# Mixture-of-experts blocks: gate and up in one product of two column groups each, down by output columns, and a scatter in four row groups

## The chip, the cores and the metric

One core of a Trainium2 chip. The metric is the device time of one execution in microseconds; a kernel's time is the median of several runs. Before the change it is 1415.79 us, the median of three runs from 1414.69 to 1415.9.

## What is computed

One layer of a streaming encoder for 256 tokens of 2048 features, in float32: an input projection, two groups of attention heads, an output projection with a LayerNorm, and then a mixture of experts with a second LayerNorm. The change is in the experts alone. There are 32 of them, in 4 groups; each token goes to two experts of one group:

```
gate = one_hot(group) * softmax over the two best experts * group probability
for gi in range(N_GROUPS):
    h = silu(einsum('td,edf->tef', xt, w_gate[gi])) * einsum('td,edf->tef', xt, w_up[gi])
    y = y + einsum('tef,efd->td', h * gate[:, gi, :, None], w_down[gi])
x = layer_norm(ALPHA * x + y, ln2_g, ln2_b)
```

An expert has a gate matrix and an up matrix of 2048 x 512 and a down matrix of 512 x 2048, each 4 MB. All 32 experts together are 403 MB, which are read from HBM once.

## The kernel before, in words

The engines run their own programs and meet at semaphores. Up to some 400 us from the start the kernel does the projections, the attention and the routing. The routing leaves two tables in `blocks`: how many blocks of 32 tokens each expert has (at least one), and how many blocks stand before it. Then all engines go through the experts 0 to 31 in order, and in each through its blocks. n counts the blocks of all experts.

The weights go through a ring of four slots of 4 MB. In order of use they are gate 0, up 0, down 0, gate 1 and so on, and each takes the slot of the one four places earlier. SyncE (SP) issues all of these loads from one queue, in that order (`later_expert`, L402 to L412). Before it issues the up load of expert e it waits until the gate product of expert e-1 has ended for all its blocks (`gate_filled`, L409), before the down load until the up product has ended (`up_filled`, L411), and before a gate load until the down product of expert e-2 has ended (`y_filled`, L406). The first four loads are issued before the routing is known.

A block on TensorE (L1170 to L1230) goes through these steps. The gathered tokens stand turned in `xeT`, in four quarters of the features.
- Gate, and then up (L1174 to L1184): each takes 16 matmuls of 128 x 32 by 128 x 512. The four quarters of the features go to four column groups, so a PSUM bank holds four partial sums, in the partitions of the four groups. Each product first waits for the landing of its own weights.
- Fold (`folded`, L1186 to L1192): the bank, copied to SBUF by ScalarE (gate, L661) or VectorE (up, L910), is multiplied by a constant of four stacked identities, which adds the four partial sums and turns the result. Four matmuls with 32 moving columns each. The gate's fold comes right after the up product; up's fold follows after the next two steps.
- `select` (L1141) gathers the tokens of the next block; the transposes and sums of L1199 to L1206 turn the placement of this block's tokens (`place`, made by GpSimd, to `placeT`). `turn_selected` (L1149) turns the gathered tokens.
- ScalarE and VectorE make h = silu(gate) x up (L663, L913 to L917, L924) meanwhile.
- Down (L1213 to L1217): 16 matmuls of 128 x 32 by 128 x 512. The four chunks of the hidden features go to four column groups, and the four parts of 512 output columns to banks 4 to 7. Each part, when it is done, is evicted by ScalarE, times the token's gate, as a rounded high half (`ye_hi`, L669), and by VectorE as the low half that is left (`ye_lo`, L931), while the next part runs.
- Scatter (L1221 to L1230): for each part of the columns and each of the two tiles of 128 tokens, two matmuls of 128 x 128 by 128 x 512 with `placeT`, for the high and the low half. They also add the four partial sums of down. VectorE adds each part (two banks) to `acc` (L937). The next block's gate product waits for the first of these four sums (L1178).

Of the kernel before, what the change touches and what calls it, by code (L numbers as in the profile page):

```python
# [22 lines left out]
P = 128  # L23
# [59 lines left out]
def build(nc, x, w_in, rel_bias_a, sinks_b, gain_a, gain_b, w_out, ln1_g, ln1_b, w_group, b_group,  # L83
# [12 lines left out]
    with ctx:  # L96
# [35 lines left out]
        fold = sb("fold", [P, BLOCK])  # L132
# [30 lines left out]
        gu = reg_q[:, 1024:2048].rearrange("p (m f) -> p m f", m=2)  # L163
        gu_turned = reg_q[:, 1024:2048].rearrange("p (u c m) -> p u m c", u=2, c=FC)

        ye_hi = reg_q_r[:, 2048:4096]
        ye_lo = reg_v_r[:, 2048:4096]
# [75 lines left out]
        gate_sb = sem("gate_sb")  # L243
        up_sb = sem("up_sb")
        gateT_filled = sem("gateT_filled")
        upT_filled = sem("upT_filled")
# [6 lines left out]
        gate_filled = sem("gate_filled")  # L253
        up_filled = sem("up_filled")
# [23 lines left out]
        S_BANK, T_BANK, O_BANK = (2, 3, 0), (6, 4), (7, 5)  # L278

# [49 lines left out]
        silu = wk[:, 128:384].rearrange("p (s n) -> p s n", n=FC * BLOCK)  # L329
# [40 lines left out]
        def _(sp):  # L370
# [142 lines left out]
        def _(act):  # L513
# [135 lines left out]
            a.mul(reg_x[:, :], reg_x[:, :], ALPHA).then_inc(sum_added, 4)  # L649
# [28 lines left out]
        def _(dve):  # L678
# [10 lines left out]
            step(v.tensor_tensor(fold[:, :], ident[:, 0:BLOCK], ident[:, BLOCK:2 * BLOCK], ALU.add))  # L689
            step(v.tensor_tensor(fold[:, :], fold[:, :], ident[:, 2 * BLOCK:3 * BLOCK], ALU.add))  # L690
            v.tensor_tensor(fold[:, :], fold[:, :], ident[:, 3 * BLOCK:4 * BLOCK], ALU.add).then_inc(fold_ready, 1)
# [211 lines left out]
            dve.wait_ge(sum_added, 4)  # L903
            with dve.Fori(0, EXPERTS) as e:
                nb = dve.value_load(blocks[0:1, bass.ds(e, 1)], min_val=1, max_val=BLOCKS)
                g0 = dve.value_load(blocks[0:1, bass.ds(e + EXPERTS, 1)], min_val=0, max_val=64)
                with dve.Fori(0, nb) as b:
                    n = g0 + b
                    dve.wait_ge(up_filled, n + 1)
                    v.tensor_copy(gu_turned[:, 1], ps[:, 1, :].rearrange("p (m c) -> p m c", c=FC)).then_inc(up_sb, 1)  # L910

                    dve.wait_ge(exp_ready, n + 1)
                    v.tensor_scalar(silu[:, 0, :], silu[:, 0, :], 1.0, None, ALU.add).then_inc(silu_step, 1)  # L913
                    dve.wait_ge(silu_step, n * 3 + 1)
                    v.reciprocal(silu[:, 0, :], silu[:, 0, :]).then_inc(silu_step, 1)
                    dve.wait_ge(silu_step, n * 3 + 2)
                    v.tensor_tensor(silu[:, 1, :], ps[:, 4, 0:P], silu[:, 0, :], ALU.mult).then_inc(silu_step, 1)  # L917
# [5 lines left out]
                    dve.wait_ge(upT_filled, n + 1)  # L923
                    v.tensor_tensor(hT, ps[:, 5, 0:P].rearrange("p (c n) -> p c n", n=BLOCK),  # L924
# [25 lines left out]
        def _(pe):  # L950
# [213 lines left out]
            with pe.Fori(0, EXPERTS // 4) as i:  # L1164
                for s in range(4):
# [4 lines left out]
                    with pe.Fori(0, nb) as b:  # L1170
# [82 lines left out]
```

## Time and profile before

| | |
|---|---|
| median of three runs | 1415.79 us |
| the profiled execution | 1414.01 us |
| its span, from the first to the last instruction | 1412.3 us |
| TensorE busy | 1180.2 us, 84% |
| VectorE busy | 664.3 us, 47% |
| ScalarE busy | 366.1 us, 26% |
| moved by DMA | 473.02 MB, 335 GB/s over the span |
| mean granted clock of TensorE | 0.926 |

The shares of the table are means over stages with different limits. The slices and windows below show them by stage. In the chain of waits, an entry "DMA" runs from the issue of a load to its landing, and so has in it the time in which the load stood behind others. A merged row of a timeline has a count (x64); a float32 matmul is recorded as two, so the 32 matmuls of gate and up are x64.

### The profile page before, as it was taken

What the parts mean: (1) busy time and instruction counts of PE and PEld (TensorE: products, weight loads), DVE (VectorE), ACT (ScalarE), POOL (GpSimd) and SP (SyncE); (2) the same over time, 40 slices, a digit from 0 to 9 for tenths busy, and PEclk for the clock granted to TensorE, in tenths of its full rate; (3) what the DMA queues carried; (4) which work ended last, traced back from release to release, by engine and by line L of the source; (5) the groups of instructions that cost most, each with busy time, mean ns of one, the idle gap of its engine ahead of it and who ended that gap; (6) DMA issues with size and microseconds to landing.
All of it is one profiled execution on the core that took longest, in us unless ns stands there. A gap on an engine that the chain in (4) does not pass through costs nothing.

```text
span 1412.3 us, 22232 instructions
## 1 busy us (share of the span) xinstructions
PE 1180.2 (84%) x8251; PEld 701.3 (50%) x8252; DVE 664.3 (47%) x1068; ACT 366.1 (26%) x598; POOL 120.0 (8%) x325
## 2 busy tenths in 40 slices
PE   7999999989959899987998768777687777787683
PEld 7998998878823444443443323333233323333231
DVE  6544435765263555553644433453334433444337
ACT  5433325783041222221212111111111111121111
POOL 2000000100001111110111000110001000010000
PEclk9999999999979999999998998999889898999887
DMA  9755553145566987798499999999999999999993
GB/s 352 234 188 191 181 185 119 61 180 179 238 268 291 423 358 326 299 434 368 200 437 432 431 431 431 431 431 432 432 432 432 432 434 433 432 431 431 431 431 119
DMA packets 49811, 473.02 MB, mean 335 GB/s; under 512 B 7344, under 2 KB 7408, under 8 KB 36720
## 3 DMA queue, kind: packets, MB, share of 16 engines
q1 hardware_dynamic: 42960, 461.43, 78.8%
q10 hardware_dynamic: 5664, 6.90, 1.5%
q0 software_dynamic: 1152, 4.19, 0.9%
q8 instruction: 25, 0.41, 0.1%
q14 instruction: 10, 0.08, 0.0%
HBM read 470.11 MB, written 2.15 MB: 334 GB/s over the span
## 4 chain that ended last, share of the span: by engine, by line
PE 54%; DMA 41%; DVE 3%; issue 1%; ACT 1%; SPq 0%; DVEq 0%; ACTq 0%; POOL 0%; POOLq 0%
DMA ring<-in_w_up 23%; DMA ring<-in_w_gate 17%; PE ps L1181 12%; PE ps L966 7%; PE ps L967 7%; PE ps L968 7%; PE ps L1215 5%; PE ps L1145 3%; PE ps L1190 3%; PE ps L1226 2%; PE ps L1228 2%; PE ps L1038 1%; PE ps L1045 1%; PE ps L1037 1%; PE ps L957 1%
## 5 line engine op out<-in xcount | busy, mean ns | idle before, releaser
L1181 PE MATMUL ps<-ring,reg_q 128*32 128x512 f32 x2368 | 323.1, 698 | 171.8 <-DMA ring<-in_w_up 138.3
L1181 PEld LDWEIGHTS ps<-ring,reg_q 128*32 128x32 f32 x2368 | 80.8, 125 | 393.8 <-issue 190.8
L910 DVE COPY reg_q<-ps 128x512 f32<-128x512 f32 x37 | 38.6, 1043 | 417.0 <-PE ps L1181 417.0
L937 DVE TENSOR_TENSOR reg_x<-ps,reg_x 128x1024 f32<-128x1024 f32 x148 | 170.5, 1215 | 0.0
L705 DVE TENSOR_TENSOR ring_r<-ring,ring_r 128x2048 fp32r<-128x2048 f32 x52 | 117.8, 2290 | 98.6 <-ACT ring_r L535 98.5
L1215 PE MATMUL ps<-ring,work 128*32 128x512 f32 x1184 | 136.4, 601 | 4.9 <-DMA ring<-in_w_down 2.2
L931 DVE SCALAR_TENSOR_TENSOR reg_v_r<-ps,small,reg_q_r 128x512 fp32r<-128x512 f32 x148 | 111.2, 751 | 59.8 <-ACT reg_q_r L669 48.0
L535 ACT CAST ring_r<-ring 128x2048 fp32r<-128x2048 f32 x52 | 98.6, 1917 | 134.8 <-DMA ring<-in_w_in 83.9
L669 ACT ACTIVATE reg_q_r<-ps,small 128x512 fp32r<-128x512 f32 x148 | 101.8, 688 | 120.5 <-PE ps L1215 120.5
L1226 PE MATMUL ps<-reg_q_r,w_route_r 128*128 128x512 f32 x296 | 119.7, 405 | 0.0
L966 PE MATMUL ps<-reg_t_r,ring_r 128*128 128x256 f32 x416 | 118.0, 284 | 0.0
L967 PE MATMUL ps<-reg_x_r,ring_r 128*128 128x256 f32 x416 | 117.7, 283 | 0.0
L968 PE MATMUL ps<-reg_t_r,ring_r 128*128 128x256 f32 x416 | 117.7, 283 | 0.0
L1228 PE MATMUL ps<-reg_v_r,w_route_r 128*128 128x512 f32 x296 | 115.7, 391 | 0.0
L661 ACT COPY reg_q<-ps 128x512 f32<-128x512 f32 x37 | 38.7, 1047 | 289.4 <-PE ps L1181 289.4
L663 ACT ACTIVATE work<-ps 128x128 f32<-128x128 f32 x37 | 10.3, 278 | 317.6 <-PE ps L1190 317.6
L1190 PEld LDWEIGHTS ps<-fold,reg_q 128*128 128x128 f32 x592 | 71.8, 191 | 32.4 <-issue 32.4
L967 PEld LDWEIGHTS ps<-reg_x_r,ring_r 128*128 128x128 f32 x416 | 80.0, 192 | 0.0
L966 PEld LDWEIGHTS ps<-reg_t_r,ring_r 128*128 128x128 f32 x416 | 80.0, 192 | 0.1
L968 PEld LDWEIGHTS ps<-reg_t_r,ring_r 128*128 128x128 f32 x416 | 79.9, 192 | 0.0
L1190 PE MATMUL ps<-fold,reg_q 128*128 128x32 f32 x592 | 79.0, 277 | 0.0
L1215 PEld LDWEIGHTS ps<-ring,work 128*32 128x32 f32 x1184 | 41.6, 110 | 74.8 <-issue 71.6
(197 smaller groups left out, 1406.1 us busy)
## 6 DMA issues: line engine op xcount, KB each, us to landing
ring<-in_w_gate SPq DMA_DIRECT2D x32, 4096.0 KB, 33.4
ring<-in_w_up SPq DMA_DIRECT2D x32, 4096.0 KB, 34.9
ring<-in_w_down SPq DMA_DIRECT2D x32, 4096.0 KB, 32.6
ring<-in_w_in SPq DMA_DIRECT2D x36, 1024.0 KB, 5.2
ring<-in_w_out SPq DMA_DIRECT2D x16, 1024.0 KB, 5.0
reg_v<-ext_dram POOLq DMA_DIRECT2D x8, 512.0 KB, 4.0
reg_x<-in_x SPq DMA_DIRECT2D x2, 1024.0 KB, 8.3
reg_x<-in_x ACTq DMA_DIRECT2D x1, 2048.0 KB, 7.8
```

Of the source, the lines that this page charges most:

```text
L669: a.activation(ye_hi[:, j * 512:(j + 1) * 512], ps[:, 4 + j, :], ACT.Copy, scale=slot_gate).then_inc(ye_hi_ready, 1)
L705: v.tensor_tensor(lo_part(k, q), raw_part(k, q), hi_part(k, q).bitcast(f32), ALU.subtract).then_inc(part_split, 1)
L931: v.scalar_tensor_tensor(out=ye_lo[:, cols], in0=ps[:, 4 + j, :], scalar=slot_gate, in1=ye_hi[:, cols].bitcast(f32), op0=ALU.mult, op1=ALU ...
L937: v.tensor_tensor(z, ps[:, 2 * j:2 * j + 2, :], z, ALU.add).then_inc(sum_added, 1)
L966: p.matmul(out_, fh, mh, start=first, stop=False)
L967: p.matmul(out_, fh, ml, start=False, stop=False)
L968: return p.matmul(out_, fl, mh, start=False, stop=last)
L1181: ins = p.matmul(ps[q * BLOCK:(q + 1) * BLOCK, m, :], xeT[:, c, q * BLOCK:(q + 1) * BLOCK], w[:, q * 4 + c, :], start=c == 0, stop=c == 3)
L1190: ins = p.matmul(ps[:, 4 + m, c * BLOCK:(c + 1) * BLOCK], gu[:, m, c * P:(c + 1) * P], fold[:, :], start=True, stop=True)
L1215: ins = p.matmul(ps[q * BLOCK:(q + 1) * BLOCK, 4 + j, :], hT[:, q, :], wd[:, q, j * 512:(j + 1) * 512], start=True, stop=True)
L1226: p.matmul(ps[:, 2 * j + t, :], placeT[:, t, :], ye_hi[:, j * 512:(j + 1) * 512], start=True, stop=False)
L1228: ins = p.matmul(ps[:, 2 * j + t, :], placeT[:, t, :], ye_lo[:, j * 512:(j + 1) * 512], start=False, stop=True)
```

## The change

Gate and up become one product into one bank (bank 0). The features are halved and not quartered: the two halves of gate take column groups 0 and 1, those of up groups 2 and 3. The product starts when both weights have landed. It ends with one semaphore, `gu_filled`, on which SP waits before it issues the next expert's up load and, right after that, its down load. ScalarE makes one copy of the bank. The fold constant adds two partial sums and not four, and keeps gate and up apart, in 64 columns; four folds are left, all ahead of `select`. VectorE no longer copies.

Down now puts its four parts of 512 output columns into the four column groups of one bank (bank 6) and adds up the four chunks of the hidden features there. So one eviction on ScalarE and one on VectorE, of 128 x 512, take the place of four each.

The scatter takes 32 rows of `placeT` and of the evicted halves per matmul, one row group for each part of the columns, and writes the four parts of one tile of tokens to four banks. It goes by tiles: tile 0 high, tile 0 low, tile 1 high, tile 1 low. VectorE adds in three pieces: 512 columns of tile 0, its other 1536, and all 2048 of tile 1; the next block's product waits for the first.

```diff
-        fold = sb("fold", [P, BLOCK])
+        fold = sb("fold", [P, 2 * BLOCK])
...
-        gu = reg_q[:, 1024:2048].rearrange("p (m f) -> p m f", m=2)
-        gu_turned = reg_q[:, 1024:2048].rearrange("p (u c m) -> p u m c", u=2, c=FC)
+        gu = reg_q[:, 1024:1536]
+        gu_turned = gu.rearrange("p (c m) -> p m c", c=FC)
...
+        Y_BANK = 6
+        SUM_PARTS = ((0, 0, 1), (0, 1, 4), (1, 0, 4))
...
+        guT = ps[:, 4, 0:2 * FC * BLOCK].rearrange("p (c m n) -> p m c n", c=FC, m=2)
...
-                    sp.wait_ge(y_filled, ends * 4)
+                    sp.wait_ge(y_filled, ends)
                     expert_unit(e, s, 0)
                 ends = sp.value_load(blocks[0:1, bass.ds(e + EXPERTS, 1)], min_val=1, max_val=64)
-                sp.wait_ge(gate_filled, ends)
+                sp.wait_ge(gu_filled, ends)
                 expert_unit(e, s, 1)
-                sp.wait_ge(up_filled, ends)
                 expert_unit(e, s, 2)
...
-                    act.wait_ge(gate_filled, n + 1)
-                    a.copy(gu_turned[:, 0], ps[:, 0, :].rearrange("p (m c) -> p m c", c=FC)).then_inc(gate_sb, 1)
-                    act.wait_ge(gateT_filled, n + 1)
-                    a.activation(silu[:, 0, :], ps[:, 4, 0:P], ACT.Exp, scale=-1.0).then_inc(exp_ready, 1)
+                    act.wait_ge(gu_filled, n + 1)
+                    a.copy(gu_turned, ps[:, 0, :].rearrange("p (m c) -> p m c", c=FC)).then_inc(gu_sb, 1)
+                    act.wait_ge(guT_filled, n + 1)
+                    a.activation(silu[:, 0], guT[:, 0], ACT.Exp, scale=-1.0).then_inc(exp_ready, 1)
...
-                    for j in range(4):
-                        act.wait_ge(y_filled, n * 4 + (j + 1))
-                        a.activation(ye_hi[:, j * 512:(j + 1) * 512], ps[:, 4 + j, :], ACT.Copy, scale=slot_gate
-                                     ).then_inc(ye_hi_ready, 1)
+                    act.wait_ge(y_filled, n + 1)
+                    a.activation(ye_hi, ps[:, Y_BANK, :], ACT.Copy, scale=slot_gate).then_inc(ye_hi_ready, 1)
...
-                    dve.wait_ge(up_filled, n + 1)
-                    v.tensor_copy(gu_turned[:, 1], ps[:, 1, :].rearrange("p (m c) -> p m c", c=FC)).then_inc(up_sb, 1)
...
-                    for j in range(4):
-                        dve.wait_ge(ye_hi_ready, n * 4 + (j + 1))
-                        cols = slice(j * 512, (j + 1) * 512)
-                        v.scalar_tensor_tensor(out=ye_lo[:, cols], in0=ps[:, 4 + j, :], scalar=slot_gate,
-                                               in1=ye_hi[:, cols].bitcast(f32), op0=ALU.mult, op1=ALU.subtract
-                                               ).then_inc(ye_split, 1)
-                    for j in range(4):
-                        dve.wait_ge(sum_filled, n * 4 + (j + 1))
-                        z = acc[:, :, j * 512:(j + 1) * 512]
-                        v.tensor_tensor(z, ps[:, 2 * j:2 * j + 2, :], z, ALU.add).then_inc(sum_added, 1)
-                    dve.wait_ge(sum_added, n * 4 + 8)
+                    dve.wait_ge(ye_hi_ready, n + 1)
+                    v.scalar_tensor_tensor(out=ye_lo, in0=ps[:, Y_BANK, :], scalar=slot_gate,
+                                           in1=ye_hi.bitcast(f32), op0=ALU.mult, op1=ALU.subtract
+                                           ).then_inc(ye_split, 1)
+                    for t, j0, j1 in SUM_PARTS:
+                        dve.wait_ge(sum_filled, n * 2 + (t + 1))
+                        z = acc[:, t, j0 * 512:j1 * 512].rearrange("p (j f) -> p j f", f=512)
+                        v.tensor_tensor(z, ps[:, 4 * t + j0:4 * t + j1, :], z, ALU.add).then_inc(sum_added, 1)
+                    dve.wait_ge(sum_added, n * 3 + 6)
...
-                        for m, w, filled in ((0, wg, gate_filled), (1, wu, up_filled)):
+                        for m in range(2):
                             pe.wait_ge(landed[moe_slot(s, m)], moe_landed(i, s, m))
-                            if m == 0:
-                                pe.wait_ge(xeT_ready, n + 1)
-                                pe.wait_ge(sum_added, n * 4 + 1)
-                            for c in range(4):
-                                for q in range(QUARTERS):
-                                    ins = p.matmul(ps[q * BLOCK:(q + 1) * BLOCK, m, :],
-                                                   xeT[:, c, q * BLOCK:(q + 1) * BLOCK], w[:, q * 4 + c, :],
-                                                   start=c == 0, stop=c == 3)
-                            ins.then_inc(filled, 1)
...
-                        pe.wait_ge(sum_added, n * 4 + 4)
-                        folded(0, gate_sb, gateT_filled)
+                        pe.wait_ge(xeT_ready, n + 1)
+                        pe.wait_ge(sum_added, n * 3 + 1)
+                        for c in range(KC // 2):
+                            for m, w in ((0, wg), (1, wu)):
+                                for half in range(2):
+                                    k = half * (KC // 2) + c
+                                    g = 2 * m + half
+                                    ins = p.matmul(ps[g * BLOCK:(g + 1) * BLOCK, 0, :],
+                                                   xeT[:, k % 4, k // 4 * BLOCK:(k // 4 + 1) * BLOCK], w[:, k, :],
+                                                   start=c == 0, stop=c == KC // 2 - 1)
+                        ins.then_inc(gu_filled, 1)
+                        pe.wait_ge(sum_added, n * 3 + 3)
+                        pe.wait_ge(gu_sb, n + 1)
+                        for c in range(FC):
+                            ins = p.matmul(ps[:, 4, c * 2 * BLOCK:(c + 1) * 2 * BLOCK], gu[:, c * P:(c + 1) * P],
+                                           fold[:, :], start=True, stop=True)
+                        ins.then_inc(guT_filled, 1)
...
-                        folded(1, up_sb, upT_filled)
...
-                        for j in range(4):
-                            for q in range(FC):
-                                ins = p.matmul(ps[q * BLOCK:(q + 1) * BLOCK, 4 + j, :], hT[:, q, :],
-                                               wd[:, q, j * 512:(j + 1) * 512], start=True, stop=True)
-                            ins.then_inc(y_filled, 1)
+                        for q in range(FC):
+                            for j in range(4):
+                                ins = p.matmul(ps[j * BLOCK:(j + 1) * BLOCK, Y_BANK, :], hT[:, q, :],
+                                               wd[:, q, j * 512:(j + 1) * 512], start=q == 0, stop=q == FC - 1)
+                        ins.then_inc(y_filled, 1)
...
+                        pe.wait_ge(xeT_ready, n + 2)
+                        pe.wait_ge(ye_hi_ready, n + 1)
+                        def scatter(t, y, first):
+                            for j in range(4):
+                                rows = slice(j * BLOCK, (j + 1) * BLOCK)
+                                ins = p.matmul(ps[:, 4 * t + j, :], placeT[rows, t, :], y[rows, :],
+                                               start=first, stop=not first)
+                            return ins
+                        scatter(0, ye_hi, True)
+                        pe.wait_ge(ye_split, n + 1)
+                        scatter(0, ye_lo, False).then_inc(sum_filled, 1)
+                        scatter(1, ye_hi, True)
+                        scatter(1, ye_lo, False).then_inc(sum_filled, 1)
```

## Rows read from the trace of the kernel before

**Rows 1.** The page, GB/s moved in 40 equal slices of the span.
```profile
GB/s 352 234 188 191 181 185 119 61 180 179 238 268 291 423 358 326 299 434 368 200 437 432 431 431 431 431 431 432 432 432 432 432 434 433 432 431 431 431 431 119
```
**Rows 2.** Windows: stretch, length, busy us per engine (count), granted clock, DMA share, GB/s.
```profile
495.00:613.00 118.00, 117.28 (x932) 56.27 (x928) 69.50 (x97) 28.30 (x42) 16.71 (x42) 1.00 0.81 342
...
688.50:1371.00 682.50, 524.28 (x3698) 231.03 (x3690) 276.45 (x384) 112.55 (x169) 65.81 (x164) 0.90 1.00 431
```
**Rows 3.** Chain that ended last, in order of time: start, length, what.
```profile
428.70 8.77 PE ps L1181 x64
...
453.63 23.25 DMA ring<-in_w_up
...
616.02 31.45 DMA ring<-in_w_up
...
1370.99 5.39 PE ps L1181 x32
```
**Rows 4.** Timeline of SP: start, length of the issue, what is loaded.
```profile
367.55 0.35 SPq L394 DMA_DIRECT2D ring<-in_w_gate  x1
367.94 0.43 SPq L394 DMA_DIRECT2D ring<-in_w_up  x1
...
434.10 0.33 SPq L394 DMA_DIRECT2D ring<-in_w_up  x1
...
576.91 0.33 SPq L394 DMA_DIRECT2D ring<-in_w_up  x1
...
688.54 0.33 SPq L394 DMA_DIRECT2D ring<-in_w_up  x1
691.97 0.33 SPq L394 DMA_DIRECT2D ring<-in_w_down  x1
```
**Rows 5.** The ring's tile, the two loads issued from 367.5 to 368.2.
```profile
DMA to landing us min/median/max: 12.1/16.8/21.4
```
**Rows 6.** Timeline of one block of the early stretch: start, length, what, [idle before].
```profile
494.68 7.07 PE L1181 MATMUL ps<-ring,reg_q 128*32 128x512 f32 x64
...
501.68 0.97 PEld L1190 LDWEIGHTS ps<-fold,reg_q 128*128 128x128 f32 x8 [0.84 <-issue]
501.68 1.08 PE L1190 MATMUL ps<-fold,reg_q 128*128 128x32 f32 x8
...
501.82 1.04 DVE L910 COPY reg_q<-ps 128x512 f32<-128x512 f32 x1 [4.88 <-PE ps L1181]
...
504.82 0.50 PE L1204 MATMUL ps<-ones,place 128*128 128x1 f32 x4
...
505.44 0.42 DVE L920 TENSOR_SCALAR w_route_r<-ps 128x256 fp32r<-128x256 f32 x1
...
506.35 0.29 DVE L924 TENSOR_TENSOR work<-ps,work 128x128 f32<-128x128 f32 x1 [0.50 <-PE ps L1190]
...
506.79 3.64 PE L1215 MATMUL ps<-ring,work 128*32 128x512 f32 x32
...
510.36 0.50 PE L1226 MATMUL ps<-reg_q_r,w_route_r 128*128 128x512 f32 x1
...
513.91 0.39 PE L1228 MATMUL ps<-reg_v_r,w_route_r 128*128 128x512 f32 x1
514.23 0.16 PEld L1181 LDWEIGHTS ps<-ring,reg_q 128*32 128x32 f32 x8 [0.35 <-DVE reg_x L937]
```
**Rows 7.** Groups of instructions of the expert stage: count, busy us, mean ns, idle before.
```profile
L931 DVE SCALAR_TENSOR_TENSOR reg_v_r<-ps,small,reg_q_r 128x512 fp32r<-128x512 f32 x148 | 111.2, 751 | 59.8 <-ACT reg_q_r L669 48.0
L669 ACT ACTIVATE reg_q_r<-ps,small 128x512 fp32r<-128x512 f32 x148 | 101.8, 688 | 120.5 <-PE ps L1215 120.5
```
**Rows 8.** Timeline of the last block: down, and the last four sums.
```profile
1381.41 3.64 PE L1215 MATMUL ps<-ring,work 128*32 128x512 f32 x32
...
1386.50 4.61 DVE L937 TENSOR_TENSOR reg_x<-ps,reg_x 128x1024 f32<-128x1024 f32 x4
```
**Rows 9.** Windows, as rows 2: the start of the last up product.
```profile
1370.90:1374.50 3.60, 3.51 (x20) 0.87 (x24) 0.00 (x0) 0.00 (x0) 0.00 (x0) 0.50 1.01 437
```

More of the change, by code:

```diff
@@ L162, in build @@
         xeT = reg_q[:, 512:1024].rearrange("p (c n) -> p c n", n=P)
-        gu = reg_q[:, 1024:2048].rearrange("p (m f) -> p m f", m=2)
-        gu_turned = reg_q[:, 1024:2048].rearrange("p (u c m) -> p u m c", u=2, c=FC)
-        ye_hi = reg_q_r[:, 2048:4096]
-        ye_lo = reg_v_r[:, 2048:4096]
+        gu = reg_q[:, 1024:1536]
+        gu_turned = gu.rearrange("p (c m) -> p m c", c=FC)
+        ye_hi = reg_q_r[:, 2048:2560]
+        ye_lo = reg_v_r[:, 2048:2560]
         slot_gate = small[:, 56:57]
@@ L242, in build @@
         xeT_ready = sem("xeT_ready")
[L243 to L246, printed above, removed]
+        gu_sb = sem("gu_sb")
+        guT_filled = sem("guT_filled")
         exp_ready = sem("exp_ready")
@@ L252, in build @@
         sum_added = sem("sum_added")
-        gate_filled = sem("gate_filled")
-        up_filled = sem("up_filled")
+        gu_filled = sem("gu_filled")
         silu_step = sem("silu_step")
@@ L328, in build @@
         hT = wk[:, 0:128].rearrange("p (c n) -> p c n", n=BLOCK)
-        silu = wk[:, 128:384].rearrange("p (s n) -> p s n", n=FC * BLOCK)
+        silu = wk[:, 128:384].rearrange("p (s c n) -> p s c n", s=2, n=BLOCK)
+        guT = ps[:, 4, 0:2 * FC * BLOCK].rearrange("p (c m n) -> p m c n", c=FC, m=2)
         assert 3 * FC * BLOCK <= before_ranks
@@ L648, in _ @@
             act.wait_ge(x1p_ready, 1)
-            a.mul(reg_x[:, :], reg_x[:, :], ALPHA).then_inc(sum_added, 4)
+            a.mul(reg_x[:, :], reg_x[:, :], ALPHA).then_inc(sum_added, 3)
             act.wait_ge(blocks_ready, 1)
@@ L688, in _ @@
             dve.wait_ge(consts_made, 1)
-            step(v.tensor_tensor(fold[:, :], ident[:, 0:BLOCK], ident[:, BLOCK:2 * BLOCK], ALU.add))
-            step(v.tensor_tensor(fold[:, :], fold[:, :], ident[:, 2 * BLOCK:3 * BLOCK], ALU.add))
-            v.tensor_tensor(fold[:, :], fold[:, :], ident[:, 3 * BLOCK:4 * BLOCK], ALU.add).then_inc(fold_ready, 1)
+            halves = ident[:, :].rearrange("p (m h n) -> p m h n", m=2, h=2)
+            v.tensor_tensor(fold[:, :].rearrange("p (m n) -> p m n", m=2), halves[:, :, 0, :], halves[:, :, 1, :], ALU.add
+                            ).then_inc(fold_ready, 1)
             def x_lo(fills):
@@ L902, in _ @@
             v.tensor_copy(xeT, ps[:, 3, :].rearrange("p (c n) -> p c n", n=P)).then_inc(xeT_ready, 1)
-            dve.wait_ge(sum_added, 4)
+            dve.wait_ge(sum_added, 3)
             with dve.Fori(0, EXPERTS) as e:
@@ L1186, in folded @@
-                        def folded(m, in_sb, filled):
-                            pe.wait_ge(in_sb, n + 1)
-                            for c in range(FC):
-                                ins = p.matmul(ps[:, 4 + m, c * BLOCK:(c + 1) * BLOCK], gu[:, m, c * P:(c + 1) * P],
-                                               fold[:, :], start=True, stop=True)
-                            ins.then_inc(filled, 1)
-                        pe.wait_ge(sum_added, n * 4 + 4)
-                        folded(0, gate_sb, gateT_filled)
+                        pe.wait_ge(xeT_ready, n + 1)
@@ L1211, in _ @@
                         pe.wait_ge(h_ready, n + 1)
-                        for j in range(4):
-                            for q in range(FC):
-                                ins = p.matmul(ps[q * BLOCK:(q + 1) * BLOCK, 4 + j, :], hT[:, q, :],
-                                               wd[:, q, j * 512:(j + 1) * 512], start=True, stop=True)
-                            ins.then_inc(y_filled, 1)
-                        pe.wait_ge(placeT_ready, n + 1)
-                        for j in range(4):
-                            if j == 1:
-                                pe.wait_ge(xeT_ready, n + 2)
-                            pe.wait_ge(ye_split, n * 4 + (j + 1))
-                            for t in range(TILES):
-                                p.matmul(ps[:, 2 * j + t, :], placeT[:, t, :], ye_hi[:, j * 512:(j + 1) * 512],
-                                         start=True, stop=False)
-                                ins = p.matmul(ps[:, 2 * j + t, :], placeT[:, t, :], ye_lo[:, j * 512:(j + 1) * 512],
-                                               start=False, stop=True)
-                            ins.then_inc(sum_filled, 1)
+                        for q in range(FC):
+                            for j in range(4):
+                                ins = p.matmul(ps[j * BLOCK:(j + 1) * BLOCK, Y_BANK, :], hT[:, q, :],
+                                               wd[:, q, j * 512:(j + 1) * 512], start=q == 0, stop=q == FC - 1)
```

10 lines of the change are left out of this document (4 added, 6 removed).

## The prediction

> **What bounds the kernel now.** I read the page's slices first: the last nineteen all move about 431 GB/s, while the earlier ones are uneven [rows 1]. The windows say the same of the expert stage. From 688.5 to 1371 us loads run at 431 GB/s and TensorE is busy for 524 of 682 us. From 495 to 613 us TensorE is busy for 117.3 of 118 us and the loads reach only 342 GB/s [rows 2]. So the late stretch waits for weights and an early one waits for TensorE. A load is 4.19 MB: 431 GB/s make 9.7 us each, and 682.5 us hold 70 of them.
>
> How loads queue comes next. Gate and up of expert 0 were issued 0.39 us apart [rows 4] and landed 12.1 and 21.4 us after issue [rows 5]. So a load into an empty queue takes 12.1 us, and each one behind it 9.7 more, in order of issue. They do not share.
>
> The chain in order of time [rows 3], with SP's issues [rows 4], then gives the path. I call expert e's loads Ge, Ue, De. There are 37 blocks (148/4, [rows 7]) for 32 experts; from the spacing of issues experts 2, 3 and 4 have two blocks, expert 7 three, all others one.
> 1. Block 0 starts at 428.70. Its gate product frees a slot and U1 goes out at 434.10 into an empty queue. U1, D1, G2, U2 follow each other, and U2 lands at 453.63+23.25 = 476.88.
> 2. TensorE sets the pace from there: 5.4 of up, 12.5 of the rest of the block, four blocks of 19.55, then a gate product of 3.6: 99.7 us, and U5 goes out at 576.91, 100.0 after. The queue was empty again.
> 3. Seven loads (12.1+6x9.7 = 70.4) bring U7 at 616.02+31.45 = 647.47.
> 4. TensorE: up, rest, one block, gate (41.0), and U8 goes out at 688.54, again into an empty queue.
> 5. U8 to U31, 70 loads (12.1+69x9.7 = 681), end with U31's landing just ahead of up's start at 1370.99.
> 6. The tail after U31: up 5.39, down at 1381.41, last sum at 1386.50+4.61 = 1391.11 [rows 8], then the norm and the store.
>
> **The change, part by part.** *Gate and up together.* The 64 recorded matmuls keep their shape and their four column groups, so 7.07 us warm [rows 6] and 8.77 after an idle stretch [rows 3] stay. What moves is their ends. SP's wait (L409) for the gate's end becomes one for both ends. Behind it on SP stand U and D of the next expert, and the next G. Gate to up is 691.97-688.54 = 3.4 us [rows 4], so each U that went into an empty queue, U1, U5 and U8, goes out 3.4 later: **3 x 3.4 on the path**. In the saturated stretch this costs nothing. U(e+1) then goes out about 8.9 us after Ue lands, while De and G(e+1), 19.4 us of transfer, are still to come. That cover is gone exactly where the path has its three empty queues.
>
> The other side of it: TensorE now waits for U before it starts the gate. Three times on the path (U2, U7, U31) the gate was done while U was on its way, and up alone followed: 5.39 for U31, and nearly that for the other two. TensorE sat idle ahead of it, and the granted clock of 1370.9 to 1374.5 is 0.50, that is 1.2 of 2.4 GHz [rows 9]. Now both follow the landing. I take block 0, which also starts after an idle stretch: 8.77. So **3 x (8.77-5.39) = 3 x 3.4**.
>
> *One copy, four folds.* The gate's copy used to run beside the up product; now TensorE waits for the one copy. By the copy of the same size it is 1.04 us [rows 6], with two handoffs 1.2 to 1.3. The folds start at 8.3 after the block's start, not at 7.0. Four folds of 64 columns are costed as the four of 32 [rows 6]: eight weight loads take 0.97 of their 1.08 us. Bounds: 1.0 (loads set it) to 2.0 (columns set it). The other four folds (0.9 us) go away, but they stood where TensorE would otherwise wait. Select and place end 505.32-501.68 = 3.64 after the folds' start, so at 11.95. VectorE then turns the placement (ends 0.54 later), multiplies h (0.29), and down starts 0.15 after that. Down is at 12.95, before at 506.79-494.68 = 12.11 [rows 6]: **+0.85 per block**. The exponential's chain on VectorE (1.6 us) hides under select and place.
>
> *Down by output columns.* 32 recorded matmuls in four column groups as before: 3.64 [rows 6]; accumulation over q is taken as free. Three evictions on ScalarE and three on VectorE go, but the one of each is no longer hidden under the next part of down: 0.69, then 0.75 [rows 7], then handoffs, before the low half can be scattered: 1.65 after down.
>
> *Scatter.* No row of this trace has four row groups. If they run side by side, as four column groups do in down (0.11 us a matmul, [rows 6]), a pass of four takes one matmul's 0.40. If not, 4 x 0.24 (510.36 to 513.91 is 15 steps, [rows 6]), 0.95. I take side by side, the row that packs. The first sum, 512 columns, is bounded by a quarter of all four (1.15) and by the eviction of that size (0.75). I take 0.75. The next block's start then lags VectorE by 0.35 [rows 6]. The block: 12.95+3.64+1.65+0.40+0.75+0.35 = 19.75. Before: 514.23-494.68 = 19.55. **+0.2 per block**, seven such block ends on the path: 1.4. One row speaks of a floor: a new expert's U lands 7.1+12.1 = 19.2 after the block before starts, just under 19.75, so no new wait, but a shorter block would gain at most 0.5 there.
>
> *The tail* has no next block to hide the sums. Down starts +0.85. From down to the last sum it was 1391.11-1381.41 = 9.70; now 3.64+1.65+0.40+0.1+4.61 = 10.4: +0.7.
>
> *At nothing:* the fold constant made in one VectorE step instead of three (long before use), the fewer semaphores, POOL (its wait on the placed turn gets 1.3 later, under 2 us of work follow and select needs them a block on), ScalarE and VectorE queues (all behind the later wait depends on it).
>
> **Sum:** 6 x 3.4 = 20.4, +1.4, +0.85, +0.7 = 23.4 us. The profiled execution took 1414.0 (span 1412.3), so 1437.4. The median of the runs is 1.8 above it: **1439 us**.
>
> **The rivals.**
> *A. Row groups don't overlap.* Low half of the first tile ends at 19.5, eight more matmuls take 1.9, the block becomes 21.6: +2.0 over 19.55, not +0.2. Seven times 1.8 more, and about 1 in the tail: 1453. For it: no row shows row groups. Against: column groups overlap fully.
> *B. The clock falls between blocks.* Between down and the next start TensorE now has three short waits (0.8 to 1.1 us) with little work between. A cold start costs 8.77-7.07 = 1.7 us [rows 3, 6]; at the five blocks that start warm on the path, and in parts of the others, 8 to 12 us: 1449. Against: today's 495 to 613 has full clock [rows 2], though with hardly a gap. The Trainium skill (TensorE: Matmul & The Clock Gate, A second HAM failure mode) says that short idles between groups of matmuls can make the clock fall again and again. By that rule B's time would hold; today's trace can't show it, as it has no such gaps.
> *C. The saved TensorE work counts in full (the other side).* Place: the end of each block. Four folds less (0.9) and 16 scatter passes at 0.06 instead of 0.24 (2.8) are 3.7 us a block. If the waits for copy and evictions cost nothing, the five free block ends and the tail gain 3.7 each and the two that are followed by a fresh U 0.3: 22.8 against 20.4, so 1413.4, no change. It decides above 3.3 us a block. Against: TensorE runs in order, and ScalarE and VectorE need 0.69+0.75 between down and scatter. The Trainium skill (TensorE: Matmul & The Clock Gate, Part 3: Packing small matmuls) states 3.07x for four row tiles of 512 columns. By that figure the scatter's 3.7 us would be about 1.2, an estimate that leads to C only if nothing waits in between.
> *D. The four groups don't run side by side* (gate and up read two slots): gate and up would take 14 us, the early stretch 60 us more. Against: the groups are the same four.
>
> **How the numbers follow.** Forecast 0.68 (own range 1434 to 1445: three cold starts at 1.3 to 3 us extra, handoffs, folds up to 2.0). A 0.09, B 0.13, C 0.05, D 0.02, something else 0.03. The range 1433 to 1452 takes in the forecast, B and most mixtures with A. A measurement of this kernel can tell about 0.2%, 2.8 us, from no change. Slower by more: 0.94. Within: 0.04 (most of C). Faster: 0.02.
>
> **What the profile would show.** U1 at 437.5, U5 near 588, U8 near 707, U31 landing near 1389: these prove the late release. The gate and up product at 8 to 9 us after each late landing and 7.1 otherwise; an idle gap of 1.2 to 1.3 before the folds; four scatter matmuls starting within 0.1 us (if 0.24 apart, A); a granted clock of 1.00 in the early stretch (if not, B). I would be wrong if U8 went out before 700, or if blocks in the early stretch took under 19 or over 20.5 us.

## The result, and the profile after

The changed kernel takes **1446.7 us** (median of four runs, 1443.2 to 1448.2), the kernel before 1415.4 beside it: a ratio of 1.0221 (95%: 1.0208 to 1.0234), slower by 31.3 us. The forecast was 1439 with a range of its own of 1434 to 1445; the time lies above that, and inside the wider range of 1433 to 1452 that took in rival B. The profiled execution took 1448.23 us with a span of 1446.5, so 34.2 us of span are to be found.

First the page of the kernel after: busy time by engine, then the granted clock and the GB/s in 40 slices.

```profile
PE 1074.8 (74%) x7955; PEld 593.4 (41%) x7956; DVE 538.2 (37%) x881; ACT 288.9 (20%) x487; POOL 119.3 (8%) x325
...
PEclk9999999989968899988998887788778887888786
...
GB/s 353 240 175 199 180 178 107 45 204 146 316 178 347 352 348 300 246 430 417 58 435 435 432 430 429 434 435 432 428 430 435 432 431 429 433 435 432 430 400 87
```

The long run of slices at some 430 GB/s has the same level as before [rows 1]; it starts and ends later. Slice 20 shows 58 GB/s where the kernel before had 200: a longer hole ahead of the last stretch.

The windows say it by stretch: the TensorE-paced one, the load-paced one, and the first 3.4 us of two gate and up products (length, busy us per engine with the count, granted clock, DMA share, GB/s).

```profile
495.00:613.00 118.00, 98.12 (x820) 36.31 (x816) 47.89 (x65) 14.14 (x22) 16.61 (x42) 0.94 0.67 284
717.00:1399.00 682.00, 435.98 (x3440) 156.46 (x3440) 194.86 (x264) 61.67 (x96) 65.42 (x164) 0.83 1.00 431
523.90:527.30 3.40, 2.82 (x16) 0.80 (x20) 3.34 (x2) 0.00 (x0) 0.00 (x0) 0.50 0.91 395
588.80:592.20 3.40, 3.40 (x24) 0.85 (x20) 3.30 (x2) 0.00 (x0) 0.00 (x0) 0.50 0.00 0
```

Against [rows 2], TensorE is busy for 98.1 of the 118 us, not 117.3, and its granted clock there is 0.94, not 1.00. The two small windows show where the 0.06 sits: the two products that start there, blocks 4 and 7, begin at 0.50, which is 1.2 of 2.4 GHz. A product that begins so is called cold here, one at 1.00 warm. In the late stretch 88 us of TensorE's busy time are gone (524 before) and loads still run at 431: that saving bought nothing.

The chain that ended last, in order of time (start, length, what), which answers to [rows 3]:

```profile
430.26 9.53 PE ps L1175 x64
...
439.81 13.61 DMA ring<-in_w_up
...
463.45 19.14 DMA ring<-in_w_up
...
482.94 8.80 PE ps L1175 x64
...
504.02 7.12 PE ps L1175 x64
...
524.48 8.51 PE ps L1175 x64
...
545.28 7.12 PE ps L1175 x64
552.42 12.34 DMA ring<-in_w_up
564.76 1.42 issue
566.17 9.84 PE ps L1175 x64
...
588.30 8.81 PE ps L1175 x64
...
648.14 19.38 DMA ring<-in_w_up
667.86 8.50 PE ps L1175 x64
...
688.65 7.12 PE ps L1175 x64
...
708.06 8.81 PE ps L1175 x64
...
1379.33 20.09 DMA ring<-in_w_up
...
1399.77 9.47 PE ps L1175 x64
```

And the issues of U1, U5 and U8 in the timeline of SP, against [rows 4]:

```profile
439.81 0.33 SPq L396 DMA_DIRECT2D ring<-in_w_up  x1
...
597.13 0.33 SPq L396 DMA_DIRECT2D ring<-in_w_up  x1
...
716.89 0.33 SPq L396 DMA_DIRECT2D ring<-in_w_up  x1
```

With both kernels' chains laid side by side, the 34.2 us fall into these pieces (us):

| piece of the path | before | after | more | forecast |
|---|---|---|---|---|
| block 0 starts | 428.70 | 430.26 | 1.6 | 0 |
| block 0 to U1's issue | 5.40 | 9.55 | 4.15 | 3.4 |
| U1 issue to U2 landing | 42.8 | 42.8 | 0 | 0 |
| U2 landing to block 3 | 17.8 | 21.4 | 3.6 | 3.6 |
| blocks 3 to 7, four periods | 78.5 | 84.3 | 5.75 | 0.8 |
| block 7 to U5's issue | 3.7 | 8.8 | 5.1 | 3.4 |
| U5 issue to U7 landing | 70.6 | 70.4 | -0.2 | 0 |
| U7 landing to block 11 | 17.8 | 21.1 | 3.3 | 3.6 |
| block 11 | 19.56 | 19.41 | -0.15 | 0.2 |
| block 12 to U8's issue | 3.7 | 8.8 | 5.1 | 3.4 |
| U8 issue to U31 landing | 682.4 | 682.5 | 0.1 | 0 |
| U31 landing to the last sum | 20.2 | 25.9 | 5.75 | 4.95 |

The stretches of pure loading did not move at all, as forecast. The largest gap between forecast and result is the row with the four block periods. One such block, from its timeline (start, length, what, [idle before and what ended it]), against [rows 6]:

```profile
543.28 0.51 PE L1215 MATMUL ps<-reg_q_r,w_route_r 32*128 32x512 f32 x4 [0.95 <-ACT reg_q_r L669]
...
543.98 0.51 PE L1215 MATMUL ps<-reg_v_r,w_route_r 32*128 32x512 f32 x4 [0.19 <-DVE reg_v_r L923]
...
544.32 0.40 PE L1215 MATMUL ps<-reg_q_r,w_route_r 32*128 32x512 f32 x4
...
544.55 0.40 PE L1215 MATMUL ps<-reg_v_r,w_route_r 32*128 32x512 f32 x4
...
545.28 7.07 PE L1175 MATMUL ps<-ring,reg_q 128*32 128x512 f32 x64 [0.33 <-DVE reg_x L929]
...
552.42 1.02 ACT L662 COPY reg_q<-ps 128x512 f32<-128x512 f32 x1 [9.28 <-PE ps L1175]
...
553.59 1.08 PE L1182 MATMUL ps<-fold,reg_q 128*128 128x64 f32 x8 [1.24 <-ACT reg_q L662]
...
558.10 3.64 PE L1203 MATMUL ps<-ring,work 128*32 128x512 f32 x32 [0.22 <-DVE work L919]
...
566.17 9.79 PE L1175 MATMUL ps<-ring,reg_q 128*32 128x512 f32 x64 [1.82 <-issue]
```

The four row groups run side by side: the last two passes of four start 0.23 apart, where one matmul alone took 0.24 [rows 6]. The copy costs a wait of 1.24, the four folds 1.08. A warm block such as block 11 takes 19.41. But the next block, 566.17, starts not after 0.33 of waiting for VectorE but after 1.82 us that end with "issue", and its product then takes 9.79 instead of 7.07.

### The profile page after: what moved, and what is told of

It reads as the page before. It is cut to its first block, busy times and chain, and to the rows that moved or that the text cites. A ratio compares the mean times of both kernels' runs of the same rounds, so it can differ in the third digit from the quotient of the medians.

```text
span 1446.5 us, 21045 instructions
## 1 busy us (share of the span) xinstructions
PE 1074.8 (74%) x7955; PEld 593.4 (41%) x7956; DVE 538.2 (37%) x881; ACT 288.9 (20%) x487; POOL 119.3 (8%) x325
## 4 chain that ended last, share of the span: by engine, by line
PE 54%; DMA 38%; DVE 4%; issue 2%; ACT 2%; DVEq 0%; SPq 0%; ACTq 0%; POOL 0%; POOLq 0%
DMA ring<-in_w_up 37%; PE ps L1175 23%; PE ps L960 7%; PE ps L958 7%; PE ps L959 7%; PE ps L1203 2%; PE ps L1137 1%; PE ps L949 1%; PE ps L1037 1%; PE ps L1030 1%; PE ps L1029 1%; DMA reg_x<-in_x 1%; PE ps L1182 1%; DVE reg_x L929 1%; ACT reg_q L662 1%
## 5 line engine op out<-in xcount | busy, mean ns | idle before, releaser
L1175 PE MATMUL ps<-ring,reg_q 128*32 128x512 f32 x2368 | 329.3, 719 | 218.6 <-DMA ring<-in_w_up 209.2
L909 DVE TENSOR_SCALAR work<-work 128x128 f32<-128x128 f32 x37 | 8.4, 227 | 496.8 <-ACT work L664 496.8
L929 DVE TENSOR_TENSOR reg_x<-ps,reg_x 128x512 f32<-128x512 f32 (+2 forms) x111 | 168.4, 1573 | 22.7 <-PE ps L1215 22.7
L536 ACT CAST ring_r<-ring 128x2048 fp32r<-128x2048 f32 x52 | 98.5, 1910 | 134.8 <-DMA ring<-in_w_in 84.3
L923 DVE SCALAR_TENSOR_TENSOR reg_v_r<-ps,small,reg_q_r 128x512 fp32r<-128x512 f32 x37 | 27.8, 750 | 146.8 <-ACT reg_q_r L669 146.8
L1137 PE MATMUL ps<-reg_t,pick 128*32 128x512 f32 x608 | 74.8, 610 | 3.7 <-POOL pick L495 3.7
L1182 PE MATMUL ps<-fold,reg_q 128*128 128x64 f32 x296 | 39.8, 277 | 46.0 <-ACT reg_q L662 46.0
L499 POOL COPY pick_gate<-work 128x2 f32 x37 | 6.9, 185 | 782.9 <-PE ps L1193 782.9
L1182 PEld LDWEIGHTS ps<-fold,reg_q 128*128 128x128 f32 x296 | 35.8, 191 | 78.5 <-issue 78.5
L669 ACT ACTIVATE reg_q_r<-ps,small 128x512 fp32r<-128x512 f32 x37 | 25.4, 687 | 173.4 <-PE ps L1203 173.4
L1215 PE MATMUL ps<-reg_q_r,w_route_r 32*128 32x512 f32 x296 | 33.6, 439 | 35.2 <-ACT reg_q_r L669 35.2
## 6 DMA issues: line engine op xcount, KB each, us to landing
reg_v<-ext_dram POOLq DMA_DIRECT2D x8, 512.0 KB, 4.2
```

The costliest lines, as they stand in the source:

```text
L536: a.copy(hi_part(k, q), raw_part(k, q)).then_inc(part_hi, 1)
L929: v.tensor_tensor(z, ps[:, 4 * t + j0:4 * t + j1, :], z, ALU.add).then_inc(sum_added, 1)
L1137: ins = p.matmul(ps[q * BLOCK:(q + 1) * BLOCK, 2, :], pick[:, t, :], x1p[:, t, q * QD:(q + 1) * QD], start=t == 0, stop=t == TILES - 1)
L1175: ins = p.matmul(ps[g * BLOCK:(g + 1) * BLOCK, 0, :], xeT[:, k % 4, k // 4 * BLOCK:(k // 4 + 1) * BLOCK], w[:, k, :], start=c == 0, stop=c ...
L1182: ins = p.matmul(ps[:, 4, c * 2 * BLOCK:(c + 1) * 2 * BLOCK], gu[:, c * P:(c + 1) * P], fold[:, :], start=True, stop=True)
L1215: ins = p.matmul(ps[:, 4 * t + j, :], placeT[rows, t, :], y[rows, :], start=first, stop=not first)
```

## The experiments

**1 to 3. The two waits, each alone and together, on the kernel before.** First SP waits for up's end ahead of both loads:

```diff
-                sp.wait_ge(gate_filled, ends)
+                sp.wait_ge(up_filled, ends)
                 expert_unit(e, s, 1)
-                sp.wait_ge(up_filled, ends)
                 expert_unit(e, s, 2)
```


> The kernel before, with one change on SP: the next expert's up load waits for the end of the up product, not of the gate product, as in the changed kernel. Theory (late release into an empty queue): U1, U5 and U8 each go out 3.4 us later and all else follows, so 10.3 us over the kernel before, about 1425.7; U8 goes out near 699. Rival (the loads are saturated, a later release is hidden): within 1 us of the kernel before.

Measured: 1426.17 us (1425.7 to 1426.9) against 1415.57, 1.0076 (1.0059 to 1.0093): 10.6 us. The issues of U1, U5 and U8, in SP's timeline of this kernel:

```profile
439.02 0.33 SPq L394 DMA_DIRECT2D ring<-in_w_up  x1
...
585.48 0.33 SPq L394 DMA_DIRECT2D ring<-in_w_up  x1
...
700.52 0.33 SPq L394 DMA_DIRECT2D ring<-in_w_up  x1
```

The gate's lead of 3.4 us over up is lost three times. Of the 12.0 by which U8 goes out later, 0.8 is the start of block 0, at 429.51 here, and 0.7 its colder product (9.45 for 8.77); 10.5 are left for the three. Then, alone, the gate product that waits for up's weights too:

```diff
                             if m == 0:
+                                pe.wait_ge(landed[moe_slot(s, 1)], moe_landed(i, s, 1))
```


> The kernel before, with one change on TensorE: a block's gate product also waits for the landing of the up weights. Release of the slots and everything else as before. Theory (the gate product loses its cover): after U2, U7 and U31 gate and up both follow the landing, 8.8 in place of 5.4 us, three times 3.4, so 10.2 us over the kernel before, about 1425.6. Rival (TensorE has time to spare there): within 1 us of the kernel before.

Measured: 1427.28 us, 1.0081 (1.0065 to 1.0098): 11.7 us. And both edits:

> The kernel before with both of these changes. Theory: the two add up, 20.5 us over the kernel before, about 1436; what is then left of the 31 us of the changed kernel, some 11 us, belongs to the other parts (copy, scatter, clock, turnover). Rival (the two share one cause): clearly under the sum of the two single runs.

Measured: 1436.66 us (1435.3 to 1438.0), 1.0148 (1.0132 to 1.0165): 21.1 us. So two thirds of the loss comes with the two waits alone, with no matmul, copy, fold or scatter changed. The two are nearly a plain sum (10.6+11.7 = 22.3).

**4. The first half of the change alone:** gate and up side by side, one copy, four folds; down and scatter as before.

```diff
-                        folded(0, gate_sb, gateT_filled)
...
-                        folded(1, up_sb, upT_filled)
...
+                        pe.wait_ge(gu_sb, n + 1)
+                        for c in range(FC):
+                            ins = p.matmul(ps[:, 4, c * 2 * BLOCK:(c + 1) * 2 * BLOCK], gu[:, c * P:(c + 1) * P],
+                                           fold[:, :], start=True, stop=True)
+                        ins.then_inc(guT_filled, 1)
```


> The first half of the change alone: gate and up in one product, one copy, four folds ahead of select, one release for both slots; down, evictions, scatter and sums as in the kernel before. Theory: the late release and the landing wait of both (1436.7 in the run of those two alone), and 0.85 us a block for the bare copy at seven block ends and in the tail, 6.8: about 1443.5; starts that follow another block stay warm, since four groups of long scatter matmuls stand before them. Rival (the copy is made up for by the folds that go): 1437.

Measured: 1443.32 us (1441.1 to 1444.0), 1.0202 (1.0186 to 1.0218): 28.2 us. Over the two waits that is 6.7 us more; the forecast had eight times 0.85 = 6.8 for the bare copy. Warm blocks take 20.23 to 20.36 (19.55+0.85 = 20.40), but 20.78 from block 5 to block 6. The TensorE-paced stretch of this kernel, by the windows:

```profile
495.00:613.00 118.00, 109.03 (x848) 49.41 (x841) 59.41 (x84) 26.96 (x40) 15.73 (x41) 1.00 0.70 296
```

With the copy's wait in every block, the clock still stays at 1.00. So it isn't the copy by itself that brings the cold starts.

**5. The second half alone** (down by output columns, four-row-group scatter) on the kernel before.

```diff
-                        for j in range(4):
-                            for q in range(FC):
...
+                        for q in range(FC):
+                            for j in range(4):
...
-                            pe.wait_ge(ye_split, n * 4 + (j + 1))
+                        pe.wait_ge(ye_hi_ready, n + 1)
...
+                                ins = p.matmul(ps[:, 4 * t + j, :], placeT[rows, t, :], y[rows, :],
+                                               start=first, stop=not first)
```


> The kernel before with the other half of the change alone: down by output columns, one eviction each, the scatter in four row groups and the sums in three pieces; gate, up, folds and the release of slots as before. Theory 1 (the work saved counts, the clock stays up): a block that starts warm takes 18.7 us in place of 19.55, seven such ends gain 6 us on the path, the turnover to a new expert costs 1 us twice, the tail nothing: 1411 to 1413. Theory 2 (the clock falls in the waits at the block's end): some of the early blocks lose 1.4 to 2.7 us each as in the changed kernel, granted clock of 495 to 613 us under 0.97, and the time is 1416 to 1424.

Measured: 1416.63 us (1411.9 to 1421.2, ten runs), 1.0009 (0.9996 to 1.0023): no difference that can be told from noise, inside theory 2's 1416 to 1424 and above theory 1's 1411 to 1413. Its chain, and then its window, bear theory 2 out, with a granted clock of 0.96:

```profile
493.98 7.07 PE ps L1181 x64
...
513.59 7.07 PE ps L1181 x64
...
532.29 8.77 PE ps L1181 x64
...
554.02 9.88 PE ps L1181 x64
...
575.52 7.07 PE ps L1181 x64
```

```profile
495.00:613.00 118.00, 105.85 (x916) 43.23 (x908) 54.00 (x71) 15.85 (x24) 16.64 (x42) 0.96 0.79 334
```

Within an expert a warm block is 18.70 long (513.59 to 532.29), 0.85 shorter than before: a gain is there. From expert 2 to expert 3 (493.98 to 513.59) it is 19.61, and two products start cold, 1.7 and 2.8 long over 7.07. The gain is given back at once. The gate's copy runs beside the up product here as before, so the clock falls without the bare copy too.

**6 and 7. The clock.** Idle matmuls, by the kernel's own function that keeps the clock up, are put into the waits: in the changed kernel ahead of the copy's wait and behind down, in the second half alone behind down.

```diff
+                        keep_clock(5, 5)
                         pe.wait_ge(gu_sb, n + 1)
...
                         ins.then_inc(y_filled, 1)
+                        keep_clock(5, 4)
```


> The changed kernel with idle matmuls in two of TensorE's waits in each block: five of 128 x 128 after the gate and up product (while ScalarE copies, a wait of 1.24 us) and four after down (while ScalarE evicts, 0.95 us), into a bank that nothing reads. They compute nothing that is used. Theory (in the early blocks the clock falls because of the waits): granted clock from 495 to 613 us at 0.98 or more in place of 0.94, the starts of blocks 4, 6, 7 and 12 no longer cold, 5 to 8 us less than the changed kernel: 1439 to 1442. Rival (the low clock comes from what is between the waits, or from the landing waits alone): clock unchanged and 1446 to 1450.

> The second half of the change alone, with four idle matmuls of 128 x 128 after down, while ScalarE evicts. Theory (the clock takes back what the short scatter gives): the early blocks stay warm, 18.7 us each, 1410 to 1413, faster than the kernel before. Rival: the clock falls as without them, 1416 to 1419.

Measured: the changed kernel 1440.99 us (1440.1 to 1442.1), 1.0182 (1.0166 to 1.0197), 5.7 less than without them. The second half alone 1414.54 (1413.4 to 1416.5, eleven runs), 0.9997 (0.9988 to 1.0006), where 1410 to 1413 was expected. The windows, first of the changed kernel with idle matmuls:

```profile
495.00:613.00 118.00, 110.46 (x946) 48.57 (x942) 47.96 (x65) 14.30 (x22) 16.71 (x42) 0.97 0.71 300
```

then of the second half with them:

```profile
495.00:613.00 118.00, 110.54 (x988) 49.22 (x992) 58.41 (x75) 15.88 (x24) 16.63 (x42) 1.00 0.83 350
```

The granted clock rises from 0.94 to 0.97 and from 0.96 to 1.00. In the first, blocks 4, 7 and 12 now start warm and 6 still doesn't. In the second, filling the one wait behind down is enough to start every block of that stretch warm, and still nothing is gained that can be told from zero: its blocks are 18.70 within an expert but 19.60 to 20.04 where the expert changes. So there is a second cost beside the clock, and a third in the tail: in this trace U8 goes out at 686.17, 2.4 us earlier than before though block 0 starts 1.3 later, but then up after U31 takes 6.18 instead of 5.39 and down to the last sum 10.41 instead of 9.70, and the last sum ends only 0.6 earlier.

**8. The turn from one expert to the next.** On TensorE's sequencer a new expert begins with two reads from the table of blocks. In the changed kernel they take (source views of the two lines: count, ns min/median/max, first and last start):

```profile
L1159 PEldq TENSOR_LOAD <-blocks x32: 299/303/498, 428.1 to 1390.7; - x32
...
L1160 PEldq TENSOR_LOAD <-blocks x32: 296/302/321, 429.1 to 1391.5; - x32
```

Two more of the same kind are put ahead of them:

```diff
+                    for _ in range(2):
+                        pe.value_load(blocks[0:1, bass.ds(e, 1)], min_val=1, max_val=BLOCKS)
```


> The changed kernel with two more reads of the block table by TensorE's sequencer at the start of each expert, of a value that isn't used; the two that are there take 1.5 us from start to end. Theory (the turnover to a new expert is bare since the scatter is short): 1.5 us more at the two turnovers on the path (experts 2 to 3 and 3 to 4), 3 us over the changed kernel, about 1450. Rival (they are hidden behind the landing of U): within 1 us of it.

Measured: 1450.22 us (1449.5 to 1450.7), 1.0247 (1.0232 to 1.0263), 3.6 more than the changed kernel. The chain of this kernel, five block starts:

```profile
503.33 7.12 PE ps L1177 x64
...
525.10 9.47 PE ps L1177 x64
...
546.87 8.81 PE ps L1177 x64
...
570.77 8.81 PE ps L1177 x64
...
591.87 7.12 PE ps L1177 x64
```

From 503.33 to 525.10 are 21.77, before this edit 20.46. From 546.87 to 570.77 are 23.90, before 20.89, of which 1.7 is the product at 546.87 that is cold now. So each turn is 1.3 longer, 2.6 for the two on the path. What the sequencer does at the turn lies bare on the path of the changed kernel: two reads more lengthen it by their own 0.6 and as much again for what stands around them.

The sequencer's own times say the same. In the kernel before, the turn to expert 3 runs from 512.0 to 514.1, while the last scatter matmuls still start up to 513.91 [rows 6]. In the changed kernel it runs from 522.2 to 524.4, and no matmul starts between 522.69 and 524.48. Block 6 begins expert 4, where the outer loop over groups of four experts (L1156) steps as well (source views of 563.5 to 566.5, as above):

```profile
L1156 PEldq COMPARE_BRANCH  x1: 221/221/221, 563.8 to 563.8; - x1
...
L1160 PEldq TENSOR_LOAD <-blocks x1: 305/305/305, 565.0 to 565.0; - x1
```

That step, 563.7 to 564.1, comes ahead of the two reads and is about the 0.4 by which this turn is longer than the one at block 4. U4's landing at 564.76, which the chain names ahead of block 6, is not what held it: TensorE's sequencer was still ahead of its second read then.

**9 and 10. A version that might gain.** If late release costs 3.4 at each of three places, earlier release should gain there. On the kernel before, each load is cut into two halves of 2 MB, with release and landing by halves; then the same with the second half of the change and idle matmuls.

```diff
+                for m, half_done, done in ((1, gate_half, gate_filled), (2, up_half, up_filled)):
+                    sp.wait_ge(half_done, ends)
+                    expert_unit(e, s, m, (0,))
+                    sp.wait_ge(done, ends)
+                    expert_unit(e, s, m, (1,))
...
+                            for k in range(KC):
+                                if k == KC // 2:
+                                    pe.wait_ge(landed[moe_slot(s, m)], moe_landed(i, s, m))
```


> The kernel before with the opposite edit: each expert load in two DMAs of 2 MB, the 16 matmuls of gate and of up in an order that uses the first half of the weights first, and release and landing by halves (SP issues the first half of the next load when the first half of a slot has been read; TensorE starts on a landed half). Column groups and everything else as before. Theory (release into an empty queue and the wait for a landing set the path): U1, U5 and U8 go out 1.7 us earlier, 5 us; after U2 and U7 half of up is left, 3.6 us less each; the tail gains under 1 us, since down waits for D31. Together 13 us less: about 1402. Rival (the rows of 16 KB in place of 32 KB lower the rate of the saturated stretch): 1 per cent of rate is 7 us, so 1409 or more.

> The same with the second half of the change (down by output columns, scatter in four row groups) and its four idle matmuls after down. Theory: the early blocks are 0.85 us shorter, less what the bare turnover takes back, 0 to 3 us under the run with half loads alone: 1399 to 1402. Rival (the clock falls): 1403 to 1406.

Measured: 1418.99 us (1416.9 to 1420.7, ten runs), 1.0024 (1.0014 to 1.0033), where 1402 was expected; and 1414.96 (ten runs), 0.9996 (0.9987 to 1.0006), where 1399 to 1402 was. A window, a group of TensorE's waits (us, times, the longest), and one row of the timeline of the first:

```profile
688.50:1371.00 682.50, 548.25 (x3708) 234.19 (x3704) 276.26 (x384) 112.62 (x169) 65.49 (x164) 0.88 1.01 428
```

```profile
PE ps L1226 <- DMA ring<-in_w_down: 43.4, 21, 3.0
```

```profile
486.36 5.34 PE L1226 MATMUL ps<-ring,work 128*32 128x512 f32 x32 [2.75 <-DMA ring<-in_w_down]
```

Two things ate the gain. Halves run at 428 GB/s, not 431: over the 70 loads U8's issue to U31's landing grows from 682.4 to 687.8, 5.4 us. And where up ends sooner, down now waits for its own weights (43.4 us in 21 waits; in the kernel before 2.2 in 2), since D lands 9.7 after U however the halves are used. In the second kernel U8 goes out at 683.05, 5.5 earlier than before, so earlier release does gain ahead of the late stretch. No version that was run is measurably faster than the kernel before.

## Why the prediction was right, and where it was wrong

**The sign and the main term** held. The six times 3.4 = 20.4 for the two waits were measured by themselves as 21.1. The bare copy, 0.85 per block, was measured as 6.7 for eight. Up to there the sum was right to 1 us. That the whole came out inside the stated range is no merit of the rest of the sum: 1446.7 is nearer to rival B's 1449 than to 1439, and the range had been made wide enough for B.

**Side by side** held: no trace of rival A. The Trainium skill (TensorE: Matmul & The Clock Gate, Part 3: Packing small matmuls) states that matmuls in different row groups overlap, and the trace agrees, with 0.23 us for a pass of four.

**C's mechanism was right, its price wrong.** TensorE's saving does shorten the block: 0.85 in the second half alone, and some 0.9 from 20.3 to 19.41 in the whole change. From the end of down to the next start were 3.80 us [rows 6] and are 2.95 (1.65 to the low half, 1.30 from there), so the waits for the two evictions and the first sum stand where the scatter's matmuls stood. It did not decide.

**The step that failed** is the block end, "19.75 ... seven such block ends on the path: 1.4". By the forecast's own terms the second half should have made each block 0.65 shorter than with the first half alone (0.2 against 0.85), so 4.6 in seven blocks, less 0.7 in the tail: 3.9 us gained. It cost 3.3 (1446.7-1443.3, medians of four runs each whose spreads overlap by under 1 us). These 7.2 us are nearly all of the 7.7 between forecast and median. Three things make it up in the profiled execution, 7.5+2.5-2.4 = 7.6; the last two cancel by chance, and only the first was named as a rival:

- *The clock.* Rival B was priced at 8 to 12 us and given 0.13; it came in at about the lower end. In the profiled execution cold starts cost 1.4 at block 4, 2.7 at block 6, 1.7 at block 7 and 1.7 at block 12, 7.5 us together. Idle matmuls took back 5.7. The forecast's own sign for this was a granted clock below 1.00 in the early stretch (0.94), and blocks over 20.5, which three of the four were (20.46, 20.80, 20.89, 22.13). The Trainium skill (TensorE: Matmul & The Clock Gate, A second HAM failure mode) says that short idles between groups of matmuls can make the clock fall over and over; the trace agrees, with a granted clock of 0.94 and no wait of TensorE over 1.9 us in that stretch. In the second half alone the wait behind down goes with it: filled, the clock stays at 1.00. The copy's wait by itself didn't lower it. What keeps block 6 of the whole change cold with both filled was not found.
- *The turn to a new expert* was missing from the sum. Before, the sixteen scatter matmuls, 3.6 us, were queued when the sequencer went through its reads and branches. Now the last pass starts at 522.69 and the next block at 524.48. Against a warm block of 19.41 that is 1.05 more at block 4 and 1.48 at block 6. That this stretch is what the reads and register work take, experiment 8 shows by adding to it and by the sequencer's times; the second is longer by the step of the outer loop.
- *The warm block* was mis-sized the other way: 19.41, not 19.75, 2.4 us in seven. Down starts at 12.82 instead of 12.95, its 3.64 and the 1.65 to the low half are as forecast, and from the low half's first pass to the next start it is 545.28-543.98 = 1.30 instead of 1.50.

**Late issues** came out later than forecast: U1 at 439.8 (437.5), U5 at 597.1 (588), U8 at 716.9 (707). Of U8's 9.9 us, 7.5 are the cold starts, 2.5 the turns, 0.75 block 0's colder product and 1.6 block 0's own start, which lies ahead of all that was changed and varies between 428.5 and 430.3 in the runs that are equal up to there; the shorter warm blocks give some 2 back.

**The tail** was right in its parts: gate and up after U31 9.42 instead of 5.39 (4.0; forecast 3.4), down 0.72 later still (0.85), down to the last sum 10.39 instead of 9.70 (0.7).

## What to carry to other kernels

Where one queue of loads sets the time, look for the moments when it runs empty: only there did it matter here when a slot came free, and joining two steps that released one slot each gives away the lead of the first at every such moment. Work taken off an engine that mostly waits is worth nothing where it waits, and where it doesn't, ask what the removed work was covering: here sixteen queued matmuls hid the sequencer's turn to the next expert, and with them in place the clock stayed at 1.00. Costing a block as a sum of durations needs one block of each kind, the first after a turn among them, not one warm block times seven.

## What the runs showed of the hardware that was not expected

- TensorE's granted clock fell to 0.50 in a stretch in which the waits were 1.24 ahead of the folds, 0.22 ahead of down, 0.95 and 0.19 in the scatter, and 0.33 to 1.8 ahead of the next block, with none over 1.9. Idle matmuls in two of these waits brought it from 0.94 to 0.97; in the kernel with the second half alone, idle matmuls in the one wait behind down brought it from 0.96 to 1.00.
- Two table reads on TensorE's sequencer take 0.30 us each, but the whole turn to a new expert 2.1 to 2.2 us (512.0 to 514.1 before, 522.2 to 524.4 after), and 0.4 more where the outer loop steps. In the kernel before, with sixteen scatter matmuls queued, the two turns cost 0 and 0.35 (periods of 19.55 and 19.90); in the changed kernel 1.05 and 1.48.
- The same weights in 2 MB loads came at 428 GB/s, in 4 MB loads at 431, on the same queue.
